# Routing two token tiles early and reordering the opening loads of a mixture-of-experts decoder step

## The chip, the cores and the metric

The kernel runs on one core of a Trainium2 chip. The core has TensorE (PE in the profile, its weight loads PEld), VectorE (DVE), ScalarE (ACT), GpSimd (POOL), and SyncE (SP), which issues most of the DMAs. Each engine works through its own list of instructions in order and waits on semaphores for the others. The metric is the device time of one execution in microseconds.

## The reference, cut to what matters

320 tokens (256 of a prompt and 8 x 8 of a decode batch) of width 1024 go through one layer:

```
xn = rmsnorm(x, g_mix);  z = xn @ w_in                  # a | u | v, 512 wide each
v = layernorm(gelu(v));  gate = gelu(u) * (spatial mix of v)
h = x + concat(pool_mix(a), gate) @ w_out
hn = rmsnorm(h, g_ffn)
group  = top-1 of (hn @ w_rg + b_rg)                    # 4 groups
expert = top-2 of the 8 (hn @ w_re + b_re) in the group # 32 experts in all
h += sum over the two experts of weight * (silu(hn @ w_eg) * (hn @ w_eu)) @ w_ed
h += (p @ w_ple) * sigmoid(rmsnorm(h, g_ple) @ w_ple_gate)
y = rmsnorm(h, g_final)
```

All of it is float32. An expert's three matrices are 2 MB each, so the experts alone are 201 MB.

## The kernel before

The tokens lie in three tiles: 128, 128 and 64 rows. The kernel has an opening and a mixer, a routing stage, a loop over 16 pairs of experts, and an end.

**Opening.** SP loads the three tiles of x (L420), then the value part of w_in in two halves of 1 MB (L424), then the rest. TensorE runs `keep_warm` products on the identity (L726; one round shows as two half-products), turns each tile of x (eight transposes, L713), and VectorE multiplies the turned tile by the gain into `nT` (L1336, semaphore `nT_f`). ScalarE sums the squares of each tile; VectorE makes the roots of all three together, and `diag` from them (L1342). TensorE then runs `v_product(0)` (L746), a product that spreads the roots over rows (L766, waits for `diag_s`), `v_product(1)` and `v_product(2)`. The products a (L752) and u (L759) and the output product (L846) follow.

**Routing.** The output product is made tile by tile; in the course of the next tile's product the finished tile is turned (`turn_h`) and multiplied by the router weights (`logits`, L863). VectorE adds the product to `h` (L1467 to L1473), normalises (L1498; GpSimd multiplies the last tile at L679), and copies the turned tile (`copy_turned`, L1485). When the logits of the last tile are there, VectorE routes the three tiles in common operations (L1525 to L1557): the best group, a penalty on the others, the two best experts, and `memb`, one where a token goes to an expert. TensorE meanwhile runs the first three products of the per-layer embedding (`ple_product`, L882), then counts with `memb` and a triangular matrix which place a token has in its expert's list (L893, L896). VectorE adds these into `place` (L1560), widens them (L1576), and compares them with slot numbers (`choose`, L1568); TensorE picks with the result the rows of the first pair (`pick_slots`, L907); VectorE writes them to `cur` (L1580), and GpSimd gathers the rows of hn from memory (L636). ScalarE waits for `ex_in` and `ex2_in` (shifted logits) for two exponentials, and has nothing else to do in between, as its list is in order.

**Experts.** A pair's six matrices lie in six ring slots of 2 MB. Half a slot is a unit, twelve to a pair. Of a unit ScalarE makes a rounded high part (`high`, L1183), VectorE the rest (`low`, L1656), and TensorE multiplies both (L935, L936; one block of odd units is multiplied unsplit, L938). The rows of x are split the same way (`high_x` on ScalarE, L1145 and L1148; `low_x` on VectorE, L1628). In the first pair the units are 0 to 3 and 6 to 11, and VectorE also compares all slots (`choose(1, PAIRS)`), reads the picked rows (`all_slots`) and places the weights (`place_weights`, for which TensorE runs `turn_weights`). SP loads a slot again when its two units are done.

The order on each engine is written out by hand. Of ScalarE's in the first pair:

```
high(0)  copy_ple(0)  copy_ple(1)  high(1)  copy_ple(2)  copy_ple(3)
high(2)  copy_ple(4)  high_x(n)  high(3)  copy_ple(5)  high(6)
```

and of VectorE's: `choose(1, PAIRS)`, `low(0)`, `low_x(0)`, `low(1)`, `all_slots`, `place_weights`, `low(2)`, `low(3)`, `low(6, 7, 8, 9)`.

Of the kernel before, what the change touches and what calls it, by code (L numbers as in the profile page):

```python
# [29 lines left out]
BF16 = mybir.dt.bfloat16  # L30
# [3 lines left out]
P = 128  # L34
D = 1024
KC = D // P
# [6 lines left out]
NG = 4  # L43
# [27 lines left out]
HI_RING = 4  # L71
NOWHERE = 4096.0
# [20 lines left out]
def build(nc, x_prompt, x_sample, state_pool, p_prompt, p_sample, g_mix, w_in, w_pool, pool_scale,  # L93
# [4 lines left out]
    with ctx:  # L98
# [50 lines left out]
        with ExitStack() as mixer:  # L149
# [12 lines left out]
            sa("spacer", [P, 36 + NG * NS])  # L162
# [92 lines left out]
        ext_flat = ext[:, :, :].rearrange("p g n -> p (g n)")  # L255
        taken = [432]
# [50 lines left out]
        wv_in, wa_in, wu_in = [sem(f"w_v_in{c}") for c in range(2)], sem("w_a_in"), sem("w_u_in")  # L307
# [110 lines left out]
        def _(sp):  # L418
            for t, r in enumerate(ROWS):
                sp.dma_start(h[0:r, t, :], x_rows[t]).then_inc(x_in[t], 16)  # L420
            w_slot = [ring[:, s, :].rearrange("p (k n) -> p k n", k=KC) for s in range(3)]
            for c in range(2):
                ks = slice(c * KC // 2, (c + 1) * KC // 2)
# [284 lines left out]
        def _(pe):  # L708
# [20 lines left out]
            keep_warm(3, 0)  # L729
            for t, r in enumerate(ROWS):  # L730
# [8 lines left out]
            def v_product(t, r):  # L739
                pe.wait_ge(nT_f, t + 1)  # L740
                for k in range(KC):
                    if t == 0 and k % (KC // 2) == 0:
                        pe.wait_ge(wv_in[k // (KC // 2)], 16)
# [112 lines left out]
            def logits(t):  # L856
# [3 lines left out]
                if t == TILES - 1:  # L860
                    pe.wait_ge(lg_f, t)
# [11 lines left out]
            def ple_product(n):  # L873
# [6 lines left out]
                need(pe, ple_f, n - 1 if n > 3 else 0)  # L880
# [10 lines left out]
            for t in range(TILES):  # L891
                for c in range(t + 1):
                    mm(ps[:, PLACES, t * NE:(t + 1) * NE], before if c == t else ones_b, memb[:, c, :],  # L893
                       start=c == 0, stop=c == t)
            for c in range(TILES):
                last = mm(ps[:, PLACES, TILES * NE:(TILES + 1) * NE], ones_b, memb[:, c, :],  # L896
                          start=c == 0, stop=c == TILES - 1)
            last.then_inc(pos_s, 1)
# [968 lines left out]
```

## Time and profile before

| | us |
|---|---|
| median of 3 runs | 672.87 |
| lowest and highest | 672.44, 673.28 |
| the profiled execution | 671.81 |
| its span in the trace | 669.6 |
| TensorE, VectorE, ScalarE, GpSimd busy | 645.5, 548.2, 482.3, 140.0 |

The span runs from the first to the last instruction in the trace; the rest of the execution lies around it. A busy share is a mean over stages with different limits, so the stages have to be read one by one. PEclk is the share of TensorE's full clock that was granted. Matmul ends are modelled, so that of a group of matmuls the starts are to be trusted. Times on the timeline are from the start of the span.

### The profile page before, as it was taken

How to read it: one execution, taken by the hardware profiler on the slowest of the kernel's cores; microseconds unless marked ns; L12 is line 12 of the kernel's file. 1: busy time of each engine (PE TensorE's matmuls, PEld its weight loads, DVE VectorE, ACT ScalarE, POOL GpSimd, SP SyncE). 2: the span in 40 equal slices, each digit the busy share in tenths (PEclk: the TensorE clock that was granted, in tenths of full speed). 3: DMA queues.
4: the chain of work that ended last, by engine and by line, in shares of the span. 5: the costliest groups of instructions: out<-in, count | busy, mean ns of one | idle time of the engine just before them, and what ended most of it. 6: DMA issues, size and time to landing. Idle time of an engine off the chain costs nothing.

```text
span 669.6 us, 8763 instructions
## 1 busy us (share of the span) xinstructions
PE 645.5 (96%) x2861; PEld 452.0 (67%) x2861; DVE 548.2 (82%) x580; ACT 482.3 (72%) x458; POOL 140.0 (21%) x149
## 2 busy tenths in 40 slices
PE   9999999799999999999999999999999999998995
PEld 4567554367777777777777777677777777776442
DVE  3258123789999999999999999999999998997644
ACT  3210201659999998999999898889889888983443
POOL 4000000213151331314133140412313131410000
PEclk9999999899999999999999999999999999998998
DMA  9987933489899999999999999999999999978301
GB/s 294 388 279 311 396 128 146 167 310 361 348 405 410 430 427 427 426 429 425 428 427 430 423 428 429 426 428 428 429 426 427 429 428 428 425 323 299 151 17 63
DMA packets 32337, 237.71 MB, mean 355 GB/s; under 512 B 8924, under 2 KB 10268, under 8 KB 19509
## 3 DMA queue, kind: packets, MB, share of 16 engines
q1 hardware_dynamic: 26589, 231.33, 84.4%
q0 software_dynamic: 4624, 5.08, 2.2%
q10 hardware_dynamic: 1104, 1.05, 0.5%
q8 instruction: 11, 0.18, 0.1%
q14 instruction: 9, 0.07, 0.0%
HBM read 233.14 MB, written 14.17 MB: 369 GB/s over the span
## 4 chain that ended last, share of the span: by engine, by line
PE 65%; DMA 12%; DVE 11%; issue 6%; ACT 4%; DVEq 0%; POOL 0%; POOLq 0%; ACTq 0%; SPq 0%
PE ps L935 14%; PE ps L936 13%; DMA ring<-in_w_eu_dram 9%; DVE ring_low L1656 8%; PE ps L938 7%; PE ps L846 5%; PE ps L1047 5%; PE ps L949 5%; DMA ring<-in_w_eg_dram 3%; ACT hi L1183 3%; PE ps L713 3%; PE ps L752 3%; PE ps L759 3%; PE ps L746 3%; PE ps L882 1%
## 5 line engine op out<-in xcount | busy, mean ns | idle before, releaser
L1656 DVE TENSOR_TENSOR ring_low<-ring,hi 128x1536 fp32r<-128x1536 f32 (+1 forms) x189 | 373.7, 2018 | 14.8 <-ACT hi L1183 14.2
L1183 ACT ACTIVATE hi<-ring 128x1536 fp32r<-128x1536 f32 (+1 forms) x189 | 316.0, 1699 | 39.3 <-PE ps L936 11.7
L935 PE MATMUL ps<-hi,xr 128*128 128x512 f32 x444 | 189.8, 428 | 1.2 <-DVE ring_low L1656 1.2
L936 PE MATMUL ps<-ring_low,xr 128*128 128x512 f32 x441 | 172.8, 392 | 0.0
L654 POOL DMA_INDIRECT moe_rows<-yo,cur x30 | 57.4, 1913 | 295.2 <-DVE yo L1636 295.2
L935 PE MATMUL ps<-hi,hr 128*128 128x512 f32 x224 | 94.0, 420 | 7.9 <-DVE hr L1667 5.9
L935 PEld LDWEIGHTS ps<-hi,xr 128*128 128x128 f32 x444 | 83.4, 188 | 27.1 <-issue 8.0
L936 PEld LDWEIGHTS ps<-ring_low,xr 128*128 128x128 f32 x441 | 83.1, 188 | 22.9 <-issue 7.2
L936 PE MATMUL ps<-ring_low,hr 128*128 128x512 f32 x224 | 88.6, 396 | 0.0
L1191 ACT ACTIVATE gu<-ps 128x512 f32<-128x512 f32 x64 | 70.4, 1100 | 3.9 <-PE ps L938 3.9
L949 PEld LDWEIGHTS ps<-fold,gu 128*128 128x128 f32 x512 | 61.6, 192 | 16.5 <-issue 11.8
L938 PE MATMUL ps<-ring,xz 128*128 128x512 f32 x126 | 64.3, 592 | 0.0
L935 PEld LDWEIGHTS ps<-hi,hr 128*128 128x128 f32 x224 | 42.5, 190 | 27.3 <-DVE ring_low L1656 9.6
L949 PE MATMUL ps<-fold,gu 128*128 128x48 f32 x512 | 60.8, 272 | 0.1
L936 PEld LDWEIGHTS ps<-ring_low,hr 128*128 128x128 f32 x224 | 42.7, 191 | 9.4 <-issue 0.8
L636 POOL DMA_INDIRECT xg<-hn_rows,cur x17 | 34.0, 2002 | 23.1 <-POOL cur L628 14.0
L1636 DVE TENSOR_TENSOR yo<-ps,yo 64x1024 f32<-64x1024 f32 x30 | 36.6, 1219 | 0.5
L846 PE MATMUL ps<-ring,mixT 128*128 128x512 f32 (+1 forms) x96 | 35.5, 596 | 0.0
L1047 PE MATMUL ps<-ring,nT 128*128 128x512 f32 (+1 forms) x96 | 35.1, 595 | 0.0
L938 PE MATMUL ps<-ring,h 128*128 128x512 f32 x64 | 32.6, 591 | 0.0
L1166 ACT ACTIVATE yo<-ps 64x1024 f32<-64x1024 f32 x30 | 30.6, 1021 | 0.7
L938 PEld LDWEIGHTS ps<-ring,xz 128*128 128x128 f32 x126 | 23.7, 188 | 5.4
(246 smaller groups left out, 546.4 us busy)
## 6 DMA issues: line engine op xcount, KB each, us to landing
ring<-in_w_eu_dram SPq DMA_DIRECT2D x32, 2048.0 KB, 17.3
ring<-in_w_eg_dram SPq DMA_DIRECT2D x31, 2048.0 KB, 16.2
ring<-in_w_ed_dram SPq DMA_DIRECT2D x31, 2048.0 KB, 18.0
ring<-in_w_in_dram SPq DMA_DIRECT2D x2, 2048.0 KB, 18.2
ring<-in_w_out_dram SPq DMA_DIRECT2D x2, 2048.0 KB, 22.2
ring<-in_w_ple_gate_dram SPq DMA_DIRECT2D x2, 2048.0 KB, 12.4
moe_rows<-xg SPq DMA_DIRECT2D x1, 2560.0 KB, 8.6
more_rows<-xg SPq DMA_DIRECT2D x1, 2560.0 KB, 15.4
```

What stands on the lines that cost most here:

```text
L636: nc.gpsimd.indirect_dma_start(xg[:, :], None, hn_rows, bass.IndirectOffsetOnAxis(cur[:, 0:1].bitcast(U32), 0), bounds_check=NT - 1, oob_i ...
L654: nc.gpsimd.indirect_dma_start(rows, bass.IndirectOffsetOnAxis(cur[0:SLOTS, 1 + e:2 + e].bitcast(U32), 0), yo[mine, :], None, bounds_check ...
L846: last = mm(ps[at_half(t, half), h_bank[t] + half, :], mixT[:, k, t * P:t * P + r], w, start=k == 0, stop=k == KC - 1)
L935: mm(out, parts, hi(n, u)[:, cut], start=begin, stop=False)
L936: done = mm(out, parts, lo(n, u)[:, cut], start=False, stop=end)
L938: done = mm(out, z, raw(n, u)[:, cut], start=begin, stop=end)
L949: done = mm(p_t[:, c, j, :], gu[:, c, j, :], fold[:, :], start=True, stop=True)
L1047: done = mm(ps[at_half(t, half), 2 * t + half, :], nT[:, k, t * P:t * P + r], w, start=k == 0, stop=k == KC - 1)
L1183: acti(hi(n, u), raw(n, u)[:, 0:split(u)], ACT.Copy).then_inc(hi_ready, counted(u, first, last))
L1191: acti(gu[:, c, :, :].rearrange("p j q -> p q j"), p_gu[:, c, :].rearrange("p (q j) -> p q j", j=4), ACT.Copy).then_inc(gu_copied, 1)
L1636: V.tensor_tensor(y, out[mine, :, :], y, ALU.add).then_inc(y_added, 1)
L1656: V.tensor_tensor(lo(n, u), raw(n, u)[:, 0:split(u)], hi(n, u).bitcast(F32), ALU.subtract).then_inc(lo_ready, counted(u, first, last))
```

## The change

In the opening, the value weights come in four parts of 0.5 MB, and the loads are ordered x 0, parts 0 and 1, x 1, parts 2 and 3, x 2. The tiles 1 and 2 of x are turned inside the value products of the tile before (ahead of chunk 5 of 8). One round of `keep_warm` ahead of tile 0 and two between and after the tiles are gone. VectorE makes the roots ahead of the gain of tile 2.

In the routing, the operations on three tiles at once become `route_group(t)` and `route_expert(t)` for one tile. Tile 0 is routed after its logits; the group part of tile 1 too, its expert part after the addition of tile 2; tile 2 at the end. TensorE counts the first two tiles ahead of two embedding products (three before), and the third behind them. For the first pair only its own two experts are placed and compared (`first_place`, `choose_first`); the full places, the shifted logits for ScalarE (`ex_in`, `ex2_in`), `oh2` and the wide copy of the places come after the first rows are known.

In the first pair, TensorE picks all slots after unit 0 and turns the weights ahead of unit 3; the last tile's two embedding products are one interleaved group on the two halves of the array; ScalarE's and VectorE's orders change as the diff shows.

```diff
@@ sync
+            def load_w_v(c):
+                ks = slice(c * KC // V_PARTS, (c + 1) * KC // V_PARTS)
                 sp.dma_start(w_slot[1][:, ks, :], w_in_v[:, ks, 2 * W:3 * W]).then_inc(wv_in[c], 16)
+            load_x(0)
+            load_w_v(0)
+            load_w_v(1)
+            load_x(1)
+            load_w_v(2)
+            load_w_v(3)
+            load_x(2)
@@ tensor
-            keep_warm(3, 0)
-            for t, r in enumerate(ROWS):
-                pe.wait_ge(x_in[t], 16)
...
-                turn(t, r, 4 + 2 * (t % 2)).then_inc(nT_s, 1)
-                keep_warm(1, 0)
+            keep_warm(2, 0)
+            turn_x_rows(0)
+            keep_warm(1, 0)
...
+                    if t < TILES - 1 and k == 5:
+                        turn_x_rows(t + 1)
...
+            def ple_last_product():
+                t = TILES - 1
+                pe.wait_ge(ple_f, 2 * t)
+                for k in range(2):
+                    for half in range(2):
+                        done = mm(ps[at_half(t, half), ple_bank[2 * t + half], :], pT[:, k, t * P:t * P + NS],
+                                  w_ple_sb[:, k, half * BLOCK:(half + 1) * BLOCK], start=k == 0, stop=k == 1)
+                done.then_inc(ple_s, 2)
...
-            for n in range(3):
-                ple_product(n)
-            pe.wait_ge(memb_s, 1)
...
+            pe.wait_ge(memb_s, TILES - 1)
+            count_members(0)
+            count_members(1)
+            ple_product(0)
+            ple_product(1)
+            pe.wait_ge(memb_s, TILES)
+            count_members(2)
+            count_members(TILES).then_inc(pos_s, 1)
...
-                    if isinstance(n, int) and n == 0 and u == 2:
+                    if isinstance(n, int) and n == 0 and u == 1:
+                        pick_slots(q, 1)
+                    if isinstance(n, int) and n == 0 and u == 3:
                         turn_weights()
...
                 pick_slots(q, 0)
                 if isinstance(q, int):
+                    ple_product(2)
                     ple_product(3)
-                    ple_product(4)
                     pe.wait_ge(most_r, 1)
                 turn_x(q * ROUNDS)
-                pick_slots(q, 1)
                 if isinstance(q, int):
-                    ple_product(5)
+                    ple_last_product()
@@ scalar
                     high(1)
+                    high(2)
                     copy_ple(2)
                     copy_ple(3)
-                    high(2)
-                    copy_ple(4)
                     act.wait_ge(pads, 1)
                     high_x(n)
                     high(3)
+                    copy_ple(4)
                     copy_ple(5)
@@ vector
+            gain_x(0)
+            gain_x(1)
+            dve.wait_ge(sq, TILES)
+            mean_square(slice(0, TILES), P, 0, ms)
...
+            gain_x(2)
...
+            def route_group(t):
+                dve.wait_ge(lg_s, t + 1)
...
+                dve.wait_ge(lg_f, t + 1)
+                link(V.max(out=group_top[:, t, :], in_=grp[:, t, :]))
+                link(V.max_index(g_u[:, t, :], group_top[:, t, :], grp[:, t, :]))
+                link(V.tensor_copy(g_n[:, t, 0:1], g_u[:, t, 0:1]))
+                link(V.tensor_scalar(pen[:, t, :], e_row[:, 0:NG], g_n[:, t, 0:1], 1.0, ALU.is_equal, ALU.subtract))
+                link(V.scalar_tensor_tensor(out=groups(em)[:, t],
...
+            def route_expert(t):
+                r = ROWS[t]
+                link(V.max(out=top[:, t, :], in_=em[:, t, :]))
+                link(V.max_index(top_u[:, t, :], top[:, t, :], em[:, t, :]))
+                link(V.tensor_copy(top_n[:, t, 0:2], top_u[:, t, 0:2]))
+                link(V.tensor_scalar(oh1[:, t, :], e_row[:, :], top_n[:, t, 0:1], None, ALU.is_equal))
+                V.scalar_tensor_tensor(out=memb[0:r, t, :], in0=e_row[0:r, :], scalar=top_n[0:r, t, 1:2],
+                                       in1=oh1[0:r, t, :], op0=ALU.is_equal, op1=ALU.add).then_inc(memb_s, 1)
...
                 copy_turned(t)
+                route_group(t)
+                if t == 0:
+                    route_expert(t)
             add_mixed(TILES - 1)
+            route_expert(TILES - 2)
             copy_turned(TILES - 1)
...
+            route_group(TILES - 1)
+            route_expert(TILES - 1)
...
             first_slots(0, link)
+            V.tensor_tensor(place[:, :, :], tmp, places, ALU.add)
             link(V.tensor_reduce(m_1[:, 0, :], ps[:, PLACES, TILES * NE:(TILES + 1) * NE], AX.X, ALU.max))
             V.tensor_copy(most[:, :], m_1[:, 0, :]).then_inc(most_r, 1)
             dve.wait_ge(most_r, 1)
+            V.tensor_tensor(grp_x, grp[:, :, 0:NG], bc(group_top[:, :, 0:1], NG), ALU.subtract).then_inc(ex_in, 1)
+            V.tensor_tensor(m_t, top[:, :, 1:2], top[:, :, 0:1], ALU.subtract).then_inc(ex2_in, 1)
+            V.tensor_copy(tok[:, :, 2:3], top_n[:, :, 1:2])
+            V.tensor_tensor(oh2, numbers, bc(top_n[:, :, 1:2], NE), ALU.is_equal)
+            link(spread_places())
...
-                    choose(1, PAIRS)
                     low(0)
+                    choose(0, PAIRS)
                     low_x(0)
-                    low(1)
+                    low(1, 2)
                     all_slots(0, link)
                     place_weights()
-                    low(2)
```

## Rows read from the trace of the kernel before

**Rows 1.** Chain of waits, 0 to 60 us: start, length, engine, line.
```profile
1.61 5.31 PE ps L726 x6
6.92 0.88 PE ps L713 x8
...
12.49 6.87 PE ps L746 x16
...
20.00 10.47 PE ps L746 x48
```

**Rows 2.** The same chain, 60 to 175 us.
```profile
119.58 6.89 PE ps L882 x12
...
126.80 0.26 DVE place L1560
...
128.40 0.17 DVE cur L1580
...
129.61 3.62 DMA xg<-hn_rows,cur
...
146.13 0.87 PE ps L938 x2
```

**Rows 3.** Stage table, busy: PE, PEld, DVE, ACT, POOL; PEclk, DMA share, GB/s.
```profile
180.00:580.00 400.00, 394.56 (x1841) 301.22 (x1840) 386.99 (x299) 362.03 (x312) 109.71 (x82) 1.00 1.01 425
```

**Rows 4.** The timeline of the opening: start, length, engine, line.
```profile
0.82 0.86 SPq L420 DMA_DIRECT2D h<-in_x_prompt_dram  x2
...
2.33 1.13 SPq L424 DMA_DIRECT2D ring<-in_w_in_dram  x2
...
7.94 1.23 DVE L1336 TENSOR_TENSOR nT<-ps,g_cols 128x1024 f32<-128x1024 f32 x1 [6.75 <-PE ps L713]
...
12.46 0.68 DVE L1342 TENSOR_SCALAR perm<-ident,stat 128x128 f32<-128x128 f32 x3
```

**Rows 5.** From issue to landing: x (first row), value weights (second).
```profile
DMA to landing us min/median/max: 3.7/4.7/5.5
...
DMA to landing us min/median/max: 7.8/8.8/9.8
```

**Rows 6.** The timeline of the routing on VectorE.
```profile
122.20 0.38 DVE L1543 MAX8 win<-win 128x8 f32<-128x32 f32 x3
```

**Rows 7.** The timeline around the last addition and the last logits.
```profile
116.52 2.36 POOL L679 TENSOR_TENSOR perm<-h,g_row 64x1024 f32<-64x1024 f32 x1 [52.94 <-DVE h L1473]
...
117.62 0.69 DVE L1485 COPY nT<-ps 128x512 f32<-128x512 f32 x1 [1.19 <-PE ps L713]
...
118.36 1.22 PE L863 MATMUL ps<-rt,nT 128*64 128x36 f32 x16 [0.78 <-DVE nT L1485]
```

**Rows 8.** The timeline where VectorE and GpSimd run side by side.
```profile
37.92 0.69 DVE L1363 TENSOR_TENSOR vt<-vt,ring 128x512 f32<-128x512 f32 x1
...
42.37 1.37 DVE L1363 TENSOR_TENSOR vt<-vt,ring 128x512 f32<-128x512 f32 x1
...
42.57 0.62 POOL L602 TENSOR_SCALAR_AFFINE_SELECT wsT<-wsT 128x512 f32<-128x512 f32 x1
```

**Rows 9.** The stage table where the clock was low, columns as above.
```profile
119.60:122.00 2.40, 2.40 (x3) 1.09 (x4) 2.07 (x18) 1.95 (x3) 0.42 (x2) 0.50 0.37 82
```

**Rows 10.** ScalarE's groups, 119 to 147 us: busy us, mean ns, idle before.
```profile
L1183 ACT ACTIVATE hi<-ring 128x2048 fp32r<-128x2048 f32 x2 | 3.8, 1898 | 0.0
L1183 ACT ACTIVATE hi<-ring 128x1536 fp32r<-128x1536 f32 x2 | 3.0, 1490 | 0.0
L1139 ACT ACTIVATE ple<-ps 128x512 f32<-128x512 f32 x4 | 2.3, 596 | 1.6 <-PE ps L882 1.6
```

**Rows 11.** VectorE's timeline at the first low part of x.
```profile
135.46 1.02 DVE L1628 TENSOR_TENSOR xr<-ps,xr 128x384 fp32r<-128x384 f32 x2
```

**Rows 12.** VectorE's groups, 128.6 to 146.5 us.
```profile
L1656 DVE TENSOR_TENSOR ring_low<-ring,hi 128x2048 fp32r<-128x2048 f32 x2 | 4.6, 2286 | 0.0
...
L1568 DVE TENSOR_TENSOR win<-win 128x1920 bf16<-128x1920 bf16 x3 | 3.3, 1153 | 0.0
```

More of the change, by code:

```diff
@@ L306, in build @@
         g_mix_in, g_ffn_in = sem("g_mix_in"), sem("g_ffn_in")
-        wv_in, wa_in, wu_in = [sem(f"w_v_in{c}") for c in range(2)], sem("w_a_in"), sem("w_u_in")
+        wv_in, wa_in, wu_in = [sem(f"w_v_in{c}") for c in range(V_PARTS)], sem("w_a_in"), sem("w_u_in")
         wo_in = [sem(f"w_out_in{c}") for c in range(2)]
@@ L727, in keep_warm, with turn_x_rows @@
                        start=True, stop=True)
-            keep_warm(3, 0)
-            for t, r in enumerate(ROWS):
+            def turn_x_rows(t):
                 pe.wait_ge(x_in[t], 16)
@@ L884, in ple_product, with count_members @@
                 done.then_inc(ple_s, 1)
-            for n in range(3):
-                ple_product(n)
-            pe.wait_ge(memb_s, 1)
-            pe.wait_ge(const_s, 4)
[L891 to L898, printed above, removed]
+            def ple_last_product():
[6 more added lines that the diff above has]
+                done.then_inc(ple_s, 2)
+            def count_members(t):
+                for c in range(min(t + 1, TILES)):
+                    last = mm(ps[:, PLACES, t * NE:(t + 1) * NE], before if c == t else ones_b, memb[:, c, :],
+                              start=c == 0, stop=c == min(t, TILES - 1))
+                return last
+            pe.wait_ge(const_s, 4)
+            pe.wait_ge(memb_s, TILES - 1)
[6 more added lines that the diff above has]
+            count_members(TILES).then_inc(pos_s, 1)
             def pick_slots(q, n):
@@ L905, in pick_slots @@
                     for t in range(TILES):
-                        both = sel[:, t, 2 * i:2 * i + 2, :].rearrange("p e s -> p (e s)")
-                        last = mm(ps[:, bank, 3 * i:3 * i + 3], both, tok[:, t, :],
-                                  start=t == 0, stop=t == TILES - 1)
+                        both = sel[:, t, 2 * i:2 * i + 2, :]
+                        if isinstance(q, int) and n == 0:
+                            both = first_sel[:, 2 * t:2 * t + 2, :]
+                        last = mm(ps[:, bank, 3 * i:3 * i + 2 + n], both.rearrange("p e s -> p (e s)"),
+                                  tok[:, t, 0:2 + n], start=t == 0, stop=t == TILES - 1)
                 last.then_inc(idx_s, 1)
@@ L1329, in _, with gain_x @@
             dve.wait_ge(g_mix_in, 16)
[L1330 to L1333 removed]
+            def gain_x(t):
+                r = ROWS[t]
                 dve.wait_ge(nT_s, t + 1)
@@ L1495, in _ @@
+            V.memset(lg_all[:, TILES - 1, :], 0.0)
+            V.memset(grp[:, TILES - 1, 0:NG], 0.0)
+            V.memset(memb[NS:P, TILES - 1, :], 0.0)
+            link(V.memset(grp[:, :, NG:8], -BIG))
+            dve.wait_ge(b_in, 32)
+            dve.wait_ge(const_s, 4)
             for t in range(TILES - 1):
@@ L1527, in _ @@
-            for t in range(TILES):
-                last = V.max(out=top[:, t, :], in_=grp[:, t, :])
-            link(last)
-            for t in range(TILES):
-                last = V.max_index(g_u[:, t, :], top[:, t, :], grp[:, t, :])
-            link(last)
-            V.tensor_tensor(grp_x, grp[:, :, 0:NG], bc(top[:, :, 0:1], NG), ALU.subtract).then_inc(ex_in, 1)
-            link(V.tensor_copy(g_n, g_u))
-            link(V.tensor_tensor(pen, numbers[:, :, 0:NG], bc(g_n[:, :, 0:1], NG), ALU.is_equal))
@@ L1547, in _ @@
-            link(last)
-            V.tensor_tensor(m_t, top[:, :, 1:2], top[:, :, 0:1], ALU.subtract).then_inc(ex2_in, 1)
-            link(V.tensor_copy(top_n, top_u))
-            V.tensor_tensor(oh1, numbers, bc(top_n[:, :, 0:1], NE), ALU.is_equal)
-            link(V.tensor_tensor(oh2, numbers, bc(top_n[:, :, 1:2], NE), ALU.is_equal))
-            link(V.tensor_tensor(memb, oh1, oh2, ALU.add))
-            V.memset(memb[NS:P, 2, :], 0.0).then_inc(memb_s, 1)
-            dve.wait_ge(memb_s, 1)
+            route_group(TILES - 1)
@@ L1600, in _ @@
             dve.wait_ge(most_r, 1)
+            numbers = e_row[:, :].unsqueeze(1).to_broadcast([P, TILES, NE])
+            V.tensor_tensor(grp_x, grp[:, :, 0:NG], bc(group_top[:, :, 0:1], NG), ALU.subtract).then_inc(ex_in, 1)
[3 more added lines that the diff above has]
+            link(spread_places())
             dve.wait_ge(ge_s, 1)
```

95 lines of the change are left out of this document (45 added, 50 removed).

## The prediction

> **What bounds the kernel now.** I read the chain of waits first, in order of time, then the timeline and the stage table around each edit. From 12.5 us to 119.6 us the chain is TensorE almost without a break: the value products run from 12.49 to 30.47 us [rows 1], and what follows starts when they end. So a product that starts earlier moves everything behind it. At 119.6 us the chain goes through the end of the routing: twelve half-products of the per-layer embedding (L882), the counts, the places on VectorE, the first gather [rows 2]. From there VectorE decides when the first expert products can run. In the expert loop, 180 to 580 us, TensorE is busy 394.56 of 400 us and the DMA engines all the time (1.01) [rows 3]. Both follow from when the first products end, because a weight slot is loaded again when its products are done. I therefore count a shift at the end of unit 3 of the first pair as a shift of the end. What limits that step is the list of work on VectorE and ScalarE ahead of it.
>
> **Opening.** Before, three warm-up rounds take 5.31 us, then come three turns of x (0.88 us for the first) with a round after each, and the first product starts at 12.49 [rows 1]. After, two rounds are left: 4 of 6 half-products, so they end near 1.6 + 4 x 0.86 = 5.1. x of tile 0 lands 3.7 us after its issue at 0.82, at 4.5 [rows 4, 5]. The turn then runs at the speed of the first six half-products, which took twice the 0.43 us of the later ones; it ends near 6.9. The gain on VectorE takes 1.23 us [rows 4] and starts 0.3 later, so the product can start at 8.4. Does the weight come in time? x and the value weights, 3.25 MB, have all landed at 2.9 + 9.8 = 12.7 us [rows 4, 5]; from 0.5 MB at 4.5 that is 1.5 us for each half MB. In the new order the parts land near 6.0, 7.5, (x 1 at 9.0), 10.5 and 12.0, and x of tile 2 near 12.7. The product wants them at 8.4, 10.1, (12.7), 11.8 and 14.4: hidden, with 1.3 us to spare at the tightest. Two extra issues on SP (0.56 us each [rows 4]) put off the loads behind them by 1.1 us, but product a comes only at 32 us, so I cost them at nothing; without that cover it would be 1.1 us.
>
> Product 0 takes 6.87 us [rows 1] and a turn of 0.88 inside: done at 16.15. The roots now wait for the square of tile 2 and for the gain of tile 1 (done at 15.1), then mean, root, reciprocal, copy and three diagonals (0.68 us [rows 4]) take 1.5 us: 16.6, a stall of 0.45. Then 0.64 for the root rows, 10.47 for products 1 and 2, and 1.0 for the turn inside: 28.8 instead of 30.47. **Opening: -1.6 us.** Bounds: 0 if the parts come late after all, -2.1 without the stall.
>
> **Routing.** Moving tiles 0 and 1 ahead costs nothing until 115 us: after the logits VectorE waits for the next output product, and group and expert parts of a tile are a dozen small operations of about 0.2 us each (three MAX8 take 0.38 [rows 6]), 2.6 us in all. The exception is the expert part of tile 1, which is put between the last addition and the copy of turned tile 2. GpSimd multiplies that tile at just this time, from 116.52 for 2.36 us [rows 7]. In the trace, a VectorE operation with both inputs in SBUF takes 0.69 us, and 1.37 once, when GpSimd's selects (0.62 us each) run beside it [rows 8]: it was held until they had ended. The expert part ends in such an operation (e_row and oh1 to memb). It reaches it at about 117.2 and I take it as held to 118.88. The copy (0.69 us, at 117.62 before) then starts at 119.1, and the last logits at 119.8 instead of 118.36 [rows 7]: 1.45 us late, ending at 121.05. Without a hold the 1.1 us of small operations fit before 117.62 and cost nothing: that is the other end, 0. I take the hold, since the row is of the same kind of operation. In the Trainium skill, "SBUF — State Buffer", section "Who interferes with whom", a VectorE instruction with two SBUF inputs contends with a GpSimd instruction that reads SBUF, and the later one is blocked to the end; by that rule the sum is the one with the hold, and it speaks against the place of this edit.
>
> What it saves: four of twelve half-products ahead of the counts. The twelve took 6.89 us, where 0.43 us each make 5.16: the granted clock was 0.50, the lower of its two levels (1.2 of 2.4 GHz), from 119.6 on [rows 2, 9], and the excess of 1.7 is half of a low stretch of 3.5 us, to about 122.7. After, three counts and eight half-products start at 121.2; if the clock comes back at the same time, 1.5 us at the low level do 1.75 of them and the other 6.25 take 2.7: 125.4. The last tile's members are ready at 121.1 + 2.6 = 123.7, so they wait for TensorE. With six counts and the handover the places are there at 125.8 instead of 126.80 [rows 2]: **-1.0**. Ends: at the full clock throughout, 125.0 (-1.8); with all eight at the low level, 128.4 (+1.6). From places to the first rows took 1.77 us [rows 2] with a 96-wide addition, a 192-wide cast and three comparisons; now a 12-wide addition and one comparison of 384, about 0.5 instead of 1.1: **-0.6**.
>
> **After the first rows (F; before, 128.57).** This is where it is given back. The shifted group logits, for which ScalarE waits, now come after the first rows and after four small operations. Before, ScalarE had begun the first weight conversion at 123.5; now it begins near F + 0.95. Ahead of the first x it then has high 0, 1, 2 (1.90, 1.49, 1.90 us) and four embedding copies of 0.60 [rows 10], 7.7 us less about 0.1 of overlap each: F + 8.05. x is there at F + 5.8 (issue 1.05, 3.62 to landing [rows 2], turn 0.96), so the gather is hidden by 2.2 us and ScalarE decides. The two parts of x (about 1.0) and VectorE's low part (1.02 [rows 11]) give F + 10.1. VectorE itself: small operations to F + 2.25, wait for high 0 until F + 2.9, low 0 (2.29), the comparison (3 x 1.15, a fifteenth wider) [rows 12] to F + 8.6: it would be ready 0.5 earlier. Before, low x ended at 135.46 + 1.02 = 136.48, F + 7.9. Behind it both kernels have the same list on VectorE (low 1, 2, 3, the slots, the weights), in another order; the pick of all slots (1.2 us of TensorE) and the last embedding product fit into TensorE's gaps. So unit 3 ends 2.2 us later from F; 0.1 of that comes back, as TensorE was 0.1 behind VectorE there: F + 20.3 against 147.0 - 128.57 = 18.4 [rows 2], a round **+2.1**. Bounds: +1.1 if all idle time were to go (VectorE's longer list alone), +3.8 if the clock falls (below).
>
> **Sum:** -1.6 - 1.0 - 0.6 + 2.1 = -1.1 us. The profiled execution took 671.81 us (span 669.6), 1.06 under the median of the runs, so it would be 670.7 for such a one, and 671.8 against the median of 672.87.
>
> **Rivals.**
> *No hold, or no low clock, faster.* If the expert part of tile 1 isn't held, the eight half-products start at 119.7 and the places come at 125.0: 671.0. If it is held but the clock is not lowered, also 125.0: 671.0. If neither happens, 123.5 bounds: 669.5. For it: the hold was seen once. In the Trainium skill, "TensorE: Matmul & The Clock Gate", part 1, the watch on activity runs free and does not start with the kernel; by that rule the fall at 119 can come or not. No single run here shows which.
> *A new low clock ahead of the experts.* After the last embedding product (two pairs of 0.86 us behind the turn) TensorE has nothing from F + 7.6 to F + 10.1, and it waits for the gather just before. In the kernel before, the clock fell after TensorE had waited for the last addition and the copy [rows 7]. A fall of the same 3.5 us under the first two units costs 1.7: 673.5. Against it: the wait for the first gather passed without one.
> *The opening gives nothing.* The weight parts share the DMA engines with x, and a part late by 3 us leaves 673.4.
> *Slower.* The clock stays low through the first expert units: half of the low stretch is lost. From a stretch of 5.0 us on, which is what the opening shows (six half-products, 5.31 us), the loss is 2.5 and the kernel takes 674.3; with 7 us, 675.3. TensorE has 7 us of work there up to unit 2, with VectorE feeding it, so it would also be busier than in the opening, which speaks against it.
>
> **How the numbers follow.** Chances: forecast 0.37 (own range 671.2 to 672.6), no hold or no low clock 0.32, new low clock 0.16, opening without gain 0.07, slower 0.08. A change under about 0.2% (1.35 us) can't be told from none. Faster by more means under 671.5: the first rival and about a third of the forecast, 0.45. Slower by more means over 674.2: 0.08. The rest, 0.47, is the same. The range goes from 669.6, where the first rival ends, to 673.6, which takes in the second and third.
>
> **What would show it.** The first value product at 8.4 us and the end of product 2 near 28.8. The copy of turned tile 2 starting some 2.6 us after the last addition rather than 1.2, with GpSimd's multiplication ending just before. TensorE, not the members, as releaser of the places. ScalarE idle until about 1 us after the first rows and then busy without a gap until the first x; VectorE waiting for x some half us. The granted clock in the pauses before the first expert product. Wrong would be: value products that stop for weights, a low x that does not wait for ScalarE, or a loop whose loads end at the same time as before.

## The result and the profile after

| | before | after |
|---|---|---|
| median of 5 runs, us | 672.44 | 677.58 |
| lowest and highest, us | 671.69, 673.28 | 675.62, 678.68 |
| the profiled execution, its span, us | 671.81, 669.6 | 678.02, 675.7 |
| TensorE's mean granted clock in it | 0.992 | 0.984 |

The change makes the kernel slower: the ratio of after to before is 1.0072, with a 95% interval of 1.0057 to 1.0088 (5.1 us by the medians). The forecast of 671.8 us and its range, which ended at 673.6, were wrong. The line numbers have moved: L729 is the turn, L767 the value product, L883 the logits, L901 and L911 the products of the embedding and its last one, L941 the picks, L969, L970 and L972 the unit products, L1220 `high`, L1176 the embedding copies.

**Opening.** The chain of waits of the kernel after (start, length, engine, line) answers to [rows 1]:

```profile
3.78 11.36 DMA h<-in_x_sample_dram
...
17.18 0.69 DVE perm L1382 x3
...
17.91 0.91 PE ps L787 x2
18.82 4.29 PE ps L767 x10
...
30.52 1.64 PE ps L729 x10
```

The value products end at 30.52 us, where they ended at 30.47 before. The chain now starts with a load: the 64 rows of tile 2 take 11.36 us from their issue to 15.14, and the product with the roots, which need them, starts at 17.91. The timeline shows the early start that the change brought and the pause that takes it back:

```profile
7.97 4.89 PE L767 MATMUL ps<-ring,nT 128*128 128x512 f32 x10 [0.56 <-DVE nT L1371]
...
17.91 0.91 PE L787 MATMUL ps<-perm 128*128 128x384 f32 x2 [1.59 <-DVE perm L1382]
```

**Routing.** The timeline of VectorE and GpSimd between the last addition and the copy of turned tile 2, which answers to [rows 7]:

```profile
115.79 0.68 DVE L1514 TENSOR_TENSOR h<-h,xg 64x512 f32<-64x512 f32 x1
116.40 0.18 DVE L1557 MAX8 win<-win 128x8 f32<-128x32 f32 x1
...
116.69 0.18 DVE L1558 FIND_INDEX8 win<-win 128x8 uint32<-128x32 f32 x1
116.91 2.03 DVE L1559 CAST win<-win 128x2 f32<-128x2 uint32 x1
...
119.25 0.25 DVE L1561 SCALAR_TENSOR_TENSOR win<-e_row,win 128x32 bf16<-128x32 f32 x1
119.42 0.68 DVE L1526 COPY nT<-ps 128x512 f32<-128x512 f32 x1
...
116.55 2.36 POOL L695 TENSOR_TENSOR perm<-h,g_row 64x1024 f32<-64x1024 f32 x1 [52.94 <-DVE h L1514]
```

A cast of two columns takes 2.03 us and ends at 118.94, when GpSimd's multiplication ends (118.91). The copy starts at 119.42 instead of 117.62, though the last addition is at the same time as before.

**From the last logits to unit 3.** The chain of waits, which answers to [rows 2]:

```profile
120.16 1.92 PE ps L883 x16
...
122.28 5.10 PE ps L901 x8
...
128.69 0.15 DVE cur L1627
...
129.54 0.12 ACT win L1169
...
135.82 1.09 ACT ple L1176 x2
136.95 3.68 PE ps L911 x8
140.64 0.73 PE ps L969
...
150.93 0.87 PE ps L972 x2
```

And the stage table of the same time (length; busy PE, PEld, DVE, ACT, POOL; PEclk, DMA share, GB/s), which answers to [rows 9]:

```profile
117.00:119.00 2.00, 0.62 (x6) 0.48 (x5) 1.96 (x2) 0.65 (x2) 1.92 (x1) 0.87 0.35 147
119.00:121.00 2.00, 0.84 (x8) 0.84 (x9) 1.28 (x5) 0.53 (x2) 0.00 (x0) 0.50 0.00 0
...
123.00:125.00 2.00, 2.00 (x4) 0.86 (x3) 1.72 (x10) 0.13 (x1) 0.13 (x2) 0.50 1.12 262
125.00:127.00 2.00, 2.00 (x6) 0.82 (x5) 0.22 (x2) 0.00 (x0) 0.00 (x0) 0.92 0.96 393
...
135.00:137.00 2.00, 0.05 (x2) 0.05 (x2) 2.00 (x3) 2.00 (x5) 0.00 (x0) 0.64 0.59 213
137.00:140.00 3.00, 3.00 (x8) 0.72 (x8) 2.64 (x4) 2.18 (x4) 0.00 (x0) 0.50 1.01 431
140.00:142.00 2.00, 2.00 (x5) 1.16 (x4) 2.00 (x2) 1.29 (x3) 0.00 (x0) 0.50 0.20 82
142.00:143.00 1.00, 1.00 (x5) 0.82 (x4) 0.73 (x1) 1.00 (x1) 0.00 (x0) 0.81 0.00 0
```

Twice TensorE stands still and its clock falls from the higher level (2.4 GHz, PEclk 1.00) to the lower (1.2 GHz, 0.50). The first time it waits 1.45 us for the last addition, turns tile 2 in 1.09 us and waits 2.54 us for the copy; the second time it waits 1.71 us for the gather, turns x in 0.96 us and waits 2.28 us. Each time the clock falls within the second wait. From about 118.5 to 125 us the lower clock stretches the logits (1.92 us, 1.22 before) and the eight half-products (5.10). From about 135.5 to 142.5 it stretches the last embedding product (3.68 us; 1.94 at the full clock, below) and the first unit. The wait of 2.28 us is for copies on ScalarE; the view of the waits names them (engine and line, the releaser, us in total, times, longest):

```profile
PE ps L911 <- ACT ple L1176: 2.3, 1, 2.3
```

**Behind it.** Unit 3 ends at 150.93 + 0.87 = 151.80 against 147.00 before, 4.8 us later. In the loop the load on the chain that started at 361.15 before starts 4.81 us later. The two loads on the chain, before and after the change:

```profile
361.15 18.33 DMA ring<-in_w_eu_dram
...
419.44 20.98 DMA ring<-in_w_eu_dram
```

```profile
365.96 19.52 DMA ring<-in_w_eu_dram
...
425.47 20.99 DMA ring<-in_w_eu_dram
```

The second one starts 6.03 us later, and the end stays that much later (span 675.7 against 669.6). The further 1.2 us are a load of 19.52 us in this execution that took 18.33 before.

To put the loss into places I cut the time into stretches by four marks of the trace: **A**, the end of the last addition to `h`; **F**, the first rows written to `cur`; **U0**, the start of the first unit product; **U3**, the end of unit 3. The marks show where TensorE's clock and the order each act.

| | A | A to F | F to U0 | U0 to U3 |
|---|---|---|---|---|
| before | 116.43 | 12.13 | 8.73 | 9.70 |
| after | 116.47 | 12.37 | 11.73 | 11.21 |
| difference | +0.04 | +0.24 | +3.00 | +1.51 |
| forecast | -1.6 | -1.6 | +2.1, both stretches together | |

### The profile page after: what moved, and what is told of

Its sections match the earlier page's. It is cut to its first block, busy times and chain, and to the rows that moved or that the text cites. A ratio compares the mean times of both kernels' runs of the same rounds, so it can differ in the third digit from the quotient of the medians.

```text
span 675.7 us, 8764 instructions
## 1 busy us (share of the span) xinstructions
PE 645.4 (96%) x2855; PEld 451.5 (67%) x2855; DVE 553.7 (82%) x591; ACT 481.8 (71%) x458; POOL 138.3 (20%) x149
## 4 chain that ended last, share of the span: by engine, by line
PE 63%; DMA 14%; DVE 11%; issue 6%; ACT 5%; SPq 0%; DVEq 0%; ACTq 0%
PE ps L969 14%; PE ps L970 13%; DMA ring<-in_w_eu_dram 9%; DVE ring_low L1710 7%; PE ps L972 7%; PE ps L867 5%; PE ps L1084 5%; PE ps L983 5%; ACT hi L1220 3%; DMA ring<-in_w_eg_dram 3%; PE ps L773 3%; PE ps L780 3%; PE ps L729 2%; DMA h<-in_x_sample_dram 2%; PE ps L767 2%
## 5 line engine op out<-in xcount | busy, mean ns | idle before, releaser
L1220 ACT ACTIVATE hi<-ring 128x1536 fp32r<-128x1536 f32 (+1 forms) x189 | 315.7, 1699 | 40.8 <-PE ps L970 10.4
L969 PE MATMUL ps<-hi,xr 128*128 128x512 f32 x444 | 190.8, 430 | 0.7 <-DVE ring_low L1710 0.7
L970 PE MATMUL ps<-ring_low,xr 128*128 128x512 f32 x441 | 173.1, 393 | 0.0
L969 PEld LDWEIGHTS ps<-hi,xr 128*128 128x128 f32 x444 | 83.8, 189 | 27.6 <-issue 9.1
L969 PE MATMUL ps<-hi,hr 128*128 128x512 f32 x224 | 93.9, 419 | 8.6 <-DVE hr L1721 6.4
L970 PEld LDWEIGHTS ps<-ring_low,xr 128*128 128x128 f32 x441 | 83.4, 189 | 23.2 <-issue 7.7
L970 PE MATMUL ps<-ring_low,hr 128*128 128x512 f32 x224 | 88.6, 395 | 0.0
L972 PE MATMUL ps<-ring,xz 128*128 128x512 f32 x126 | 64.3, 592 | 0.0
L969 PEld LDWEIGHTS ps<-hi,hr 128*128 128x128 f32 x224 | 42.5, 190 | 28.6 <-DVE ring_low L1710 10.1
L970 PEld LDWEIGHTS ps<-ring_low,hr 128*128 128x128 f32 x224 | 42.8, 191 | 9.3 <-issue 0.7
L972 PE MATMUL ps<-ring,h 128*128 128x512 f32 x64 | 32.6, 591 | 0.0
L972 PEld LDWEIGHTS ps<-ring,xz 128*128 128x128 f32 x126 | 23.7, 188 | 5.5
```

What stands on the lines that cost most here:

```text
L969: mm(out, parts, hi(n, u)[:, cut], start=begin, stop=False)
L970: done = mm(out, parts, lo(n, u)[:, cut], start=False, stop=end)
L972: done = mm(out, z, raw(n, u)[:, cut], start=begin, stop=end)
L1220: acti(hi(n, u), raw(n, u)[:, 0:split(u)], ACT.Copy).then_inc(hi_ready, counted(u, first, last))
```

## The experiments

Two theories. **W, waits by order:** the exponentials now come after the first rows; ScalarE is late by that, its embedding copies 2 and 3, which the diff also puts behind `high(2)`, are late, `ple_last_product` waits for them (`ple_f`), and unit 0 stands behind it on TensorE. **C, the clock:** the longer pauses on TensorE let its clock fall earlier and once more, and what is lost is the time at the lower level. For the opening: tile 2's load comes too late for the roots. All kernels compute everything that the reference asks for; they differ in order, or add products on the identity whose results nobody reads. Each ratio is to the kernel before on the same chip.

| kernel | median us | ratio to before | interval |
|---|---|---|---|
| after | 677.58 | 1.0072 | 1.0057 to 1.0088 |
| exponentials early | 671.99 | 0.9997 | 0.9986 to 1.0008 |
| expert part late | 674.55 | 1.0029 | 1.0017 to 1.0041 |
| copies early | 674.02 | 1.0031 | 1.0013 to 1.0049 |
| TensorE kept busy | 670.95 | 0.9979 | 0.9970 to 0.9988 |
| tile 2 of x earlier | 677.58 | 1.0077 | 1.0062 to 1.0091 |
| the three orders | 670.31 | 0.9976 | 0.9955 to 0.9996 |
| orders and kept busy | 668.20 | 0.9937 | 0.9924 to 0.9949 |
| before, kept busy | 670.69 | 0.9973 | 0.9960 to 0.9986 |
| orders and kept busy, old opening | 668.45 | 0.9941 | 0.9928 to 0.9954 |
| orders and kept busy, with the hold | 668.87 | 0.9956 | 0.9940 to 0.9972 |

The stretches of the profiled executions, as above, with the end of the value products (the start of the turn behind them; 30.40 before, 30.45 after):

| kernel | value products end | A | A to F | F to U0 | U0 to U3 |
|---|---|---|---|---|---|
| exponentials early | 31.73 | 117.76 | 12.77 | 8.78 | 10.37 |
| expert part late | 29.90 | 115.93 | 11.00 | 11.72 | 11.39 |
| copies early | 29.85 | 115.88 | 11.56 | 10.10 | 10.36 |
| TensorE kept busy | 30.54 | 116.57 | 9.99 | 10.20 | 10.40 |
| tile 2 of x earlier | 30.08 | 116.10 | 11.91 | 11.71 | 10.99 |
| the three orders | 29.77 | 115.80 | 11.49 | 8.78 | 10.36 |
| orders and kept busy | 29.23 | 115.25 | 8.85 | 8.78 | 10.36 |
| before, kept busy | 30.13 | 116.16 | 10.68 | 8.77 | 9.67 |
| orders and kept busy, old opening | 29.64 | 115.67 | 8.87 | 8.77 | 10.36 |
| orders and kept busy, with the hold | 28.32 | 114.35 | 9.92 | 8.81 | 10.35 |

**Exponentials early.** The two subtractions that ScalarE's exponentials wait for go back ahead of the wait for the places, and two small operations behind them (the copy into `tok` and `oh2`) with them:

```diff
+            V.tensor_tensor(grp_x, grp[:, :, 0:NG], bc(group_top[:, :, 0:1], NG), ALU.subtract).then_inc(ex_in, 1)
+            V.tensor_tensor(m_t, top[:, :, 1:2], top[:, :, 0:1], ALU.subtract).then_inc(ex2_in, 1)
...
             places = ps[:, PLACES, 0:TILES * NE].rearrange("p (t e) -> p t e", t=TILES)
...
             dve.wait_ge(most_r, 1)
-            V.tensor_tensor(grp_x, grp[:, :, 0:NG], bc(group_top[:, :, 0:1], NG), ALU.subtract).then_inc(ex_in, 1)
-            V.tensor_tensor(m_t, top[:, :, 1:2], top[:, :, 0:1], ALU.subtract).then_inc(ex2_in, 1)
```

> The shifted group logits, the shifted second logits, the copy into tok and oh2 are made while VectorE waits for the places, not after the first rows. Theory W (order): the end of unit 3 moved from 147.0 to 151.8 us because ScalarE began its first conversion at 129.75 instead of 123.5 and everything behind it queued up: its copies 2 and 3 of the embedding ended at 136.9, and the last embedding product and then unit 0 (140.6) waited for them. With the exponentials early ScalarE begins at about 125.3, the copies end near 132.7, the last embedding product follows the turn of x at 134.7, and unit 0 starts near 137: unit 3 ends 3 to 4 us earlier than in the changed kernel, and the kernel takes about 674 us, ratio to before near 1.002. Theory C (clock): the loss is that TensorE runs at its lower level from 119 to 125 and from 135.5 to 142.6 us; the pauses stay, so the kernel stays within 1 us of the changed one, ratio 1.006 to 1.008.

TensorE's timeline there:

```profile
135.33 0.96 PE L729 MATMUL ps<-ident,xg 112*128 112x112 f32 x8 [1.64 <-DMA xg<-hn_rows,cur]
136.22 1.94 PE L911 MATMUL ps<-w_ple_sb,ple 128*64 128x512 f32 x8
139.31 0.47 PE L969 MATMUL ps<-hi,xr 128*128 128x512 f32 x1 [1.16 <-issue]
```

The last product follows the turn without a wait and takes 1.94 us; F to U0 is 8.78 us, as before the change, and the ratio falls by 0.0075, 5.0 us of 672.5. The wait is gone here, and with it the second fall of the clock, so this run alone does not part the theories. Its A to F stays at 12.77. The profiled execution (675.93 us) is the slowest of eleven, and its value products end 1.3 us later than before.

**Expert part late.** The expert part of tile 1 behind the copy, so that GpSimd's multiplication doesn't hold what the logits wait for:

```diff
-            route_expert(TILES - 2)
             copy_turned(TILES - 1)
             inverse_root(TILES - 1).then_inc(rinv_s, 1)
+            route_expert(TILES - 2)
```

> The expert part of tile 1 is moved behind the copy of turned tile 2 and the inverse root. If the hold by GpSimd's multiplication (the 0.2 us cast took 2.03 us beside it) sets the last logits, the copy starts near 117.6 instead of 119.4, the logits end 1.8 us or more earlier (more if the clock is then not lowered), and the places come about 2 us earlier: 675.5 us, ratio near 1.004. If TensorE at the lower level sets the places whatever the hold does (theory C), less than 0.7 us of it arrives: ratio 1.006 to 1.008.

```profile
117.13 0.69 DVE L1526 COPY nT<-ps 128x512 f32<-128x512 f32 x1 [1.20 <-PE ps L729]
...
118.72 0.17 DVE L1559 CAST win<-win 128x2 f32<-128x2 uint32 x1
```

On VectorE's timeline the cast takes 0.17 us once GpSimd is done. A to F falls by 1.37 us, the ratio by 0.0043 (2.9 us). The clock still falls (the logits take 1.92 us), and the two later stretches are those of the kernel after.

**Copies early.** ScalarE's embedding copies 2 and 3 ahead of `high(2)`:

```diff
                     high(1)
-                    high(2)
                     copy_ple(2)
                     copy_ple(3)
+                    high(2)
```

> ScalarE copies embedding products 2 and 3 ahead of the third conversion, as in the kernel before, so the last embedding product need not wait for them. Theory W: that product follows the turn of x at once (134.7 us), and unit 0 starts at the ready x, 138.9 instead of 140.6: 1.7 us earlier at the end of unit 3, 675.8 us, ratio near 1.005. Theory C: only the pause moves; the clock falls all the same and units 0 and 1 lose 1 us or more at the lower level, so less than 1 us arrives, ratio 1.006 or more.

```profile
132.43 0.96 PE L729 MATMUL ps<-ident,xg 112*128 112x112 f32 x8 [1.84 <-DMA xg<-hn_rows,cur]
133.74 3.57 PE L911 MATMUL ps<-w_ple_sb,ple 128*64 128x512 f32 x8 [0.35 <-ACT ple L1176]
137.54 0.47 PE L969 MATMUL ps<-hi,xr 128*128 128x512 f32 x1 [0.23 <-issue]
```

The wait for the copies is 0.35 us instead of 2.28. The last product still takes 3.57 us, as the clock has fallen by then, but the lower level now lies under time in which unit 0 would have waited anyhow, for the low part of x (done at 137.43): U0 comes 10.10 us after F, and U0 to U3 is at the full clock. The ratio is 0.0041 lower (2.8 us); its twelve runs spread from 671.96 to 678.87.

**TensorE kept busy.** Nothing of the order changes; products on the identity fill the pauses at the two places:

```diff
+            keep_warm(1, 6)
             turn_h(2)
+            keep_warm(2, 6)
             logits(2)
...
+                    keep_warm(1, 7)
                 turn_x(q * ROUNDS)
                 if isinstance(q, int):
+                    keep_warm(2, 7)
                     ple_last_product()
```

> Products on the identity, whose results nobody reads, fill TensorE's pauses: one round ahead of the turn of tile 2, two behind it, one ahead of the turn of the first x, two behind it. The order of everything else stays. Theory C: the granted clock stays at 1.00 from 115 to 145 us, the last logits take 1.2 instead of 1.9, eight half-products 3.5 instead of 5.1, the last embedding product 1.8 instead of 3.7, unit 0 1.9 instead of 2.9: the end of unit 3 comes 4 us or more earlier, 673.5 us, ratio near 1.002. Theory W: the waits stay (the copies still end at 136.9 or 2 us before), so no more than the clock's own part after them, 2 to 3 us, arrives: ratio 1.003 to 1.005. If neither holds, nothing changes: 1.007.

```profile
117.65 1.98 PE L742 MATMUL ps<-ident 128*128 128x512 f32 x4
120.27 1.12 PE L883 MATMUL ps<-rt,nT 128*64 128x36 f32 x16 [0.64 <-DVE nT L1530]
...
121.41 3.68 PE L903 MATMUL ps<-w_ple_sb,ple 128*128 128x512 f32 x8
...
134.89 1.94 PE L913 MATMUL ps<-w_ple_sb,ple 128*64 128x512 f32 x8
136.76 0.50 PE L971 MATMUL ps<-hi,xr 128*128 128x512 f32 x1
```

The stage table of the time in question, columns as above:

```profile
115.00:127.00 12.00, 10.24 (x55) 5.32 (x54) 8.92 (x33) 4.38 (x6) 2.80 (x3) 1.00 0.56 201
127.00:137.00 10.00, 8.34 (x30) 3.46 (x29) 8.84 (x18) 9.72 (x14) 2.82 (x19) 1.00 0.72 259
137.00:144.00 7.00, 7.00 (x72) 5.40 (x72) 6.78 (x15) 2.87 (x3) 1.42 (x2) 1.00 0.45 145
```

The granted clock is 1.00 from 100 to 150 us. With the hold and the late exponentials both still there, the ratio falls by 0.0093 (6.3 us), to faster than before. This is what parts the theories: the waits without the low clock don't make the kernel slower. (The kernel before pays for a low clock of its own; with that taken away too, see "Before, kept busy", the two are level.) But F to U0 is 10.20 here, 1.42 more than with early exponentials at the same clock, so W holds for that much.

**Tile 2 of x earlier.** Its load ahead of value parts 2 and 3:

```diff
             load_x(1)
+            load_x(2)
             load_w_v(2)
             load_w_v(3)
-            load_x(2)
```

> The changed kernel with x of tile 2 loaded right behind x of tile 1 and ahead of the parts 2 and 3 of the value weights. If the late tile 2 (landed at 15.1 us, where 12.7 was expected) is what took the gain of the opening, its squares end near 11.5, the diagonals near 15.5, the root product follows the first value product without the pause of 1.6 us, and the end of the third value product moves from 30.5 to about 29.0: 676.0 us, ratio near 1.005. If instead the parts 2 and 3 now come late and the first product stops for them, it stays at 30.5: ratio 1.006 to 1.008.

```profile
12.80 1.13 PE L767 MATMUL ps<-ring,nT 128*128 128x512 f32 x2 [1.79 <-DMA ring<-in_w_in_dram]
...
17.55 0.91 PE L787 MATMUL ps<-perm 128*128 128x384 f32 x2 [0.16 <-DVE perm L1382]
```

The pause of 1.59 us ahead of the roots becomes one of 1.79 in product 0, which waits for a weight part. No change in time that shows: this order moved the wait from the roots to product 0.

**The three orders** (exponentials early, expert part late, copies early; all three edits above).

> The three edits of order together: the shifted logits while VectorE waits for the places, the copies 2 and 3 ahead of the third conversion, the expert part of tile 1 behind the inverse root. No product is added. Theory W: no hold, and ScalarE is never the last: unit 0 starts 3 us after the turn of x; against the exponentials alone the hold's 1.8 us come on top: 670.5 us, ratio 0.996 to 0.998. Theory C: the pauses are shorter by the hold but the clock still falls around 119 in most executions, so it is no better than 672: ratio 0.998 to 1.001.

The ratio is 0.0096 below that of after (6.5 us). The three alone add up to 10.7, so they share a part: each also shortens a pause of TensorE. The profiled execution, at 674.16 us the slowest of six, still has the clock at 0.50 from about 118 to 125, and A to F at 11.49.

**Orders and kept busy.** The same, with one round of `keep_warm` ahead of and behind `turn_h(2)` and one ahead of `turn_x`.

> The three edits of order and three rounds of warm-up products: one ahead of the turn of tile 2, one behind it, one ahead of the turn of the first x. If waits and clock are two separate losses, it is better than either: the last logits end at 119.6, the places come at 123.7, the first rows at 125, unit 3 ends near 143.5 and the kernel takes 668 to 669 us, ratio near 0.994. If the warm products only stand in for the waits (one cause, met twice), it equals the better of the two: ratio 0.997 to 0.998.

```profile
117.00:119.00 2.00, 1.60 (x21) 1.13 (x19) 1.59 (x11) 1.44 (x3) 0.71 (x1) 1.00 0.00 0
119.00:121.00 2.00, 2.00 (x8) 1.04 (x8) 1.69 (x12) 1.19 (x1) 0.42 (x2) 1.00 0.50 104
```

In the stage table PEclk is 1.00 throughout. At 668.20 us this beats both kernels, by 0.63% (0.51 to 0.76) against before, and it has the lowest median of all that were run, though the old opening below is within its interval. A to F is 8.85 us: this is what routing two tiles early gives when nothing takes it back.

**Before, kept busy.** The kernel before with a round ahead of and behind `turn_h(2)`.

> The kernel before the change with one round of warm-up products ahead of the turn of tile 2 and one behind it. Its clock was at the lower level from 119.2 to 122.7 us, in the first of the twelve half-products ahead of the counts. Theory C: this costs the kernel before 1.7 us too, so it takes 670.9 us, ratio near 0.9975, and what the warm products gave the changed kernel is not all the change's own loss. Otherwise 1.000.

A to F is 10.68 instead of 12.13, the ratio 0.9973: the lower clock cost the kernel before 1.45 us by the trace, 1.8 by the time. This is the kernel that "TensorE kept busy" has to be set against: 0.9973 here and 0.9979 there, with intervals that overlap. With the clock kept up in both, the change neither gains nor loses anything that shows; what it loses as it stands is about the difference between the two prices of the low clock, 6.3 and 1.8 us.

**Orders and kept busy, old opening.** That kernel with `V_PARTS = 2`, x loaded first, the turns ahead of the products, the former `keep_warm`, and the gain of tile 2 back ahead of the reciprocal roots.

> The best version so far (three edits of order, three warm-up rounds) with the opening of the kernel before: x first, value weights in two halves, all turns ahead of the products, three and three warm-up rounds. If the new opening gives nothing, as the profile of the changed kernel says (third value product done at 30.5 us in both), it takes 668 to 668.8 us, ratio 0.993 to 0.995. If the new opening is worth up to 1.1 us (29.4 us in the best version's own profile), it takes 669.3 us: ratio 0.995 to 0.996.

The ratio is that of the new opening (0.9941 against 0.9937, each inside the other's interval). The end of the value products tells the same: over the profiled executions the new opening gives 28.32 to 31.73 us, with a mean of 29.99 over the nine that have it (one of them with tile 2 earlier), the old one 30.40, 29.64 and 30.13, with a mean of 30.06. The new one varies more and gains nothing that shows.

**Orders and kept busy, with the hold.** That kernel with the expert part of tile 1 back ahead of the copy and a second round behind the turn.

> The best version with the expert part of tile 1 back ahead of the copy of turned tile 2 (and a second warm-up round behind the turn, so that the clock stays up). This prices the hold alone: VectorE's cast waits again for the end of GpSimd's multiplication, the last logits come 1.8 us later, nothing else changes: 670.0 us, ratio 0.996 to 0.997. If the hold is covered by the embedding products ahead of the counts, under 0.7 us of it arrives: ratio 0.994 to 0.995.

```profile
114.78 2.05 DVE L1562 CAST win<-win 128x2 f32<-128x2 uint32 x1
...
117.31 0.68 DVE L1529 COPY nT<-ps 128x512 f32<-128x512 f32 x1
```

The hold is there, and A to F is 9.92 against 8.85: 1.07 us by the trace. In time it is between 0.4 (medians, each against its kernel before) and 1.3 us (ratios), with intervals that overlap, so its price in the end is not settled closer than that. In both profiled executions the clock is 1.00, so this price has no clock in it.

## Why the prediction was wrong, point by point

The stretches and the runs at the full clock give a sum for the 4.79 us at U3:

| term | from | us |
|---|---|---|
| opening | 116.47 - 116.43 | +0.04 |
| routing early, without hold and low clock | 8.85 - 10.68 | -1.83 |
| the hold | 9.92 - 8.85 | +1.07 |
| low clock, A to F, against that of before | (12.37 - 9.92) - (12.13 - 10.68) | +1.00 |
| late exponentials | 10.20 - 8.73 | +1.47 |
| low clock, F to U0 | 11.73 - 10.20 | +1.53 |
| low clock, U0 to U3 | 11.21 - 10.40 | +0.81 |
| work moved between the units | 10.40 - 9.70 | +0.70 |

These are differences between single executions, and waits and clock are not independent: the early exponentials take away both their own 1.47 us and the 1.53 of the clock. In time, keeping TensorE busy gave back 6.3 us, more than the 4.7 of its stretches (12.37 + 11.73 + 11.21 against 9.99 + 10.20 + 10.40); the rest is not placed.

**Opening, -1.6: wrong, it gave nothing.** The step that failed is the estimate of the landings: "x of tile 2 near 12.7" by a straight line through the bytes. It landed at 15.14. The root product then came 1.6 us after product 0 had ended, for a forecast stall of 0.45, and with the load elsewhere in the order a weight part was late instead. Product 0 itself, which began at 7.97 for 8.4, also stopped: its weight loads come 0.43 us apart, and the first that needs the third part comes at 11.73, 1.08 us after the one before. The forecast had 1.3 us to spare there. The stage table shows that the line wasn't straight. Before the change and after it, from 12 to 14 us:

```profile
12.00:14.00 2.00, 2.00 (x6) 0.85 (x5) 1.90 (x11) 0.78 (x1) 0.00 (x0) 1.00 1.15 317
```

```profile
12.00:14.00 2.00, 2.00 (x11) 1.30 (x11) 0.21 (x1) 0.00 (x0) 0.00 (x0) 1.00 1.11 173
```

The DMA engines are as busy, but move 173 GB/s instead of 317. Which of the loads under way takes their time was not tried. The rival "the opening gives nothing", with a chance of 0.07, had the result right, but it gave a late weight part as the reason, where mainly tile 2 of x came late.

**Routing: the mechanism was right, the clock was not.** The hold came where it was argued and about of the size, but by another instruction: the copy began at 119.42 for 119.1. It was the cast that was held, with one input in SBUF, and not the last operation, which has two and ran when the multiplication was over. FIND_INDEX8, wholly beside the same multiplication, took 0.18 us. In the Trainium skill, "SBUF — State Buffer", section "Who interferes with whom", copies, casts and operations with a scalar can also enter modes that take the ports VectorE shares with GpSimd, where their operands meet the conditions of these modes, and then contend with it. The trace agrees in that this cast was held (2.03 us beside GpSimd, 0.17 alone); the mode it ran in is not shown. TensorE released the places, as forecast. Without the clock, routing and first rows come to -1.83 + 1.07 = -0.76. In the forecast the clock loses 0.95 us less than before (half of 1.5 against 1.7), which makes -1.7, about the -1.6 of the sum. The step that failed is "if the clock comes back at the same time", at 122.7. It fell earlier, at about 118.5, and came back at about 125, so the logits took 1.92 us and the eight half-products 5.10, and the places came at 127.62 instead of 125.8. The forecast had also given the logits 1.25 us, their length at the full clock, inside a stretch that it took as low. The first rows then took 1.22 us instead of 1.77, -0.55 for a forecast of -0.6.

**After the first rows: +2.1 was right at the full clock, in part by luck.** ScalarE began the first conversion at 129.75 (F + 0.91, forecast 0.95), took x at 136.77 (F + 7.93, forecast 8.05), and the low part of x ended at 138.86 (F + 10.0, forecast 10.1). With the clock kept up, F to U3 is 10.20 + 10.40 = 20.6 us for a forecast of 20.3 (20.5 by its own terms, 18.4 + 2.1), 2.17 more than before. But this is 1.47 up to U0 and 0.70 behind it, where the forecast had 2.2 up to the low part of x and nothing behind. In the kernel before, unit 0 began 0.81 us after that low part, here 0.20; and from U0 to U3 TensorE is busy without a break (10.40 of 10.40 us, 9.20 of 9.70 before), so the pick of all slots found no gap to fit into: its 1.2 us, less the 0.5 us of waiting that is gone, are the 0.70.

Then the clock. Two steps failed. First, "the last embedding product fit into TensorE's gaps": it waits for copies 2 and 3, which the list of ScalarE puts just ahead of x, so it can't run before them. I had counted these copies on ScalarE and not asked who waits for them. Second, the low clock ahead of the experts was only a rival, with 0.16 for a loss of 1.7 and 0.08 for more, because "the wait for the first gather passed without one". The two are one: the wait of 2.28 us behind that for the gather (1.71) leaves TensorE with 0.05 us of work from 135 to 137, the clock falls, the product takes 3.68 instead of 1.94, and unit 0 starts 1.7 us after the low part of x is there and runs its first products at the lower level. The stretch of low clock was about 6.8 us, near the upper end of the slower rival, and the argument against that rival, that TensorE would be busier there than in the opening, did not hold: it was busy all the time from 137 to 142 us, at 0.50. Together the two stretches cost 3.34 us more than the kernel before loses to its own.

**What held.** The added issues on SP cost nothing that shows (product a began at 32.16 us, 32.12 before). A shift at unit 3 is a shift of the end: 4.80 there, 4.81 at the load of 361 us.

Theory W alone is not enough, since with the clock kept up in both kernels the same waits leave the ratio where it was (0.9979 against 0.9973); theory C alone is not either, since the orders at the same clock are worth 2.75 us more (670.95 to 668.20). The order makes the pauses, and the clock multiplies them.

## What to carry to other kernels

When an instruction is moved later on one engine, follow every semaphore that the work behind it releases, also of work that looks like filler: what counts is who stands in the queue behind the one that waits. A pause on TensorE ahead of a short chain costs twice, the wait and the lower clock under what follows, so price both; here a few products on the identity in the pauses gave back 6.3 us, more than the 5.1 that the change had lost. And when a kernel with such products is compared, give them to the kernel before as well. Where a load order is changed within the same bytes, look at what the DMA engines move at each moment rather than at a mean rate: an early start of TensorE is paid back at the next tile that is late.

## What the runs showed of the hardware

A cast of 128 x 2 values was held for 2.03 us by GpSimd's multiplication, in every run that had the two side by side (2.03 to 2.05), and took 0.17 alone. The low stretches of the clock differ in length: about 3.4 us in the kernel before (119.2 to 122.6), about 6.8 us both times in the kernel after (118.5 to 125.3, 135.6 to 142.4). Half of these, 1.7 and 6.8 us, is close to what keeping TensorE busy gave back: 1.8 and 6.3. The DMA engines of the opening show a share above 1.0 at 173 GB/s as well as at 317, so the share alone tells little of how fast the data come.
